# Moving a group's norm one weight unit later in the state-space stage of a decoder layer

### What is the reference?

```python
y = y.reshape(b, s, SSM_D_INNER) * jax.nn.silu(z.astype(jnp.float32))
yg = y.reshape(b, s, SSM_GROUPS, SSM_D_INNER // SSM_GROUPS)
yg = yg * lax.rsqrt(jnp.mean(yg * yg, axis=-1, keepdims=True) + NORM_EPS)
return (yg.reshape(b, s, SSM_D_INNER) * norm_g.astype(jnp.float32)).astype(z.dtype)
```

### What does the change do?

TensorE does `sum_group` behind unit 1 in place of unit 0. VectorE does `group_variance` in c = 2, behind `step(2)`, and `group_norm` in c = 3, behind `step(3)` and directly ahead of `group_lo`. ScalarE does `group_std` in c = 2, behind `step(2)`. `group_hi` and `group_lo` stay where they were, and so does all of the first group and of the "gm" stage.

```diff
             def group(g, first):          # ScalarE
                 for c in range(16):
                     step(g * 16, U + c)
-                    if c == 1 and not first:
+                    if c == 2 and not first:
                         group_std(g - 1)
...
                     if c == 1:            # VectorE
                         dve.wait_ge(xs_taps, g * 4 + 1)
                         taps(g, 2)
-                        if not first:
-                            group_variance(g - 1)
                     if c == 2 and not first:
-                        group_norm(g - 1)
+                        group_variance(g - 1)
                     if c == 3:
                         if first:
                             dve.wait_ge(lo_ready, U + c + 1 + LEAD)
                         else:
+                            group_norm(g - 1)
                             group_lo(g - 1)
                             dve.wait_ge(y_ssm_lo, g)
                         sum_to(z[:, 0:2, :], g * 4, B, block_done)
...
                     unit(g * 16, U + c, of(act1), c % 4, g * 4, B + c // 4)   # TensorE
-                    if c == 0 and not first:
+                    if c == 1 and not first:
                         sum_group(g - 1)
```

### What did one profiled run look like?

The page is one execution under the profiler, slowest core; times in us unless marked ns, Lnnn a source line. Parts: engine busy times, 40 slices in busy tenths (PEclk is TensorE's granted clock), DMA queues, the critical chain, the costliest instruction groups (busy, mean ns, idle before and its releaser), DMA issues.

```text
span 2017.3 us, 30900 instructions
## 1 busy us (share of the span) xinstructions
PE 1933.7 (96%) x10974; PEld 1677.7 (83%) x10974; DVE 1266.3 (63%) x1498; ACT 969.9 (48%) x1120; POOL 90.9 (5%) x115
## 2 busy tenths in 40 slices
PE   4999999999999999999999799999999999999795
PEld 3888888888888888888888588888888888888584
DVE  5555555666667888875555776556556655655855
ACT  3444545555445555565444444444444444444452
POOL 1000000000000111100001100000000000001011
PEclk8999999999999999999999899999999999999897
DMA  7655555555555655546555255555555655555252
GB/s 190 214 187 169 175 175 170 185 187 187 188 187 167 228 167 175 169 164 205 190 186 188 93 185 187 190 177 197 188 188 180 200 186 190 180 195 179 83 178 92
DMA packets 99536, 359.19 MB, mean 178 GB/s; under 512 B 11384, under 2 KB 11512, under 8 KB 99488
## 3 DMA queue, kind: packets, MB, share of 16 engines
q1 hardware_dynamic: 97056, 351.32, 52.6%
q0 software_dynamic: 2272, 7.12, 1.5%
q10 hardware_dynamic: 160, 0.14, 0.0%
HBM read 354.82 MB, written 3.70 MB: 178 GB/s over the span
## 4 chain that ended last, share of the span: by engine, by line
PE 90%; DVE 5%; DMA 2%; ACT 2%; issue 1%; POOL 0%; DVEq 0%; SPq 0%; ACTq 0%; POOLq 0%
PE ps L1227 58%; PE ps L1229 30%; DMA w_raw<-w_stream 2%; DVE merged L660 1%; DVE w_lo L593 1%; ACT w_hi L291 1%; DVE x_T L666 1%; DVE rs L624 1%; PE ps L1370 0%; DMA x_T<-x_in 0%; DVE ev L633 0%; DVE xs L798 0%; POOL group_sq L1184 0%; POOL group_sq L1181 0%; ACT right L304 0%
## 5 line engine op out<-in xcount | busy, mean ns | idle before, releaser
L1227 PE MATMUL ps<-act,w_hi 128*128 128x512 f32 x5008 | 1769.2, 397 | 28.6 <-DVE act L639 26.7
L1229 PE MATMUL ps<-act,w_lo 128*128 128x256 f32 x5008 | 1405.8, 281 | 0.0
L1227 PEld LDWEIGHTS ps<-act,w_hi 128*128 128x128 f32 x5008 | 943.7, 188 | 252.9 <-DVE act L639 28.5
L593 DVE TENSOR_TENSOR w_lo<-w_raw,w_hi 128x1024 fp32r<-128x1024 f32 x662 | 815.6, 1244 | 500.2 <-ACT w_hi L291 497.2
L1229 PEld LDWEIGHTS ps<-act,w_lo 128*128 128x128 f32 x5008 | 948.9, 189 | 0.2
L291 ACT ACTIVATE w_hi<-w_raw 128x1024 fp32r<-128x1024 f32 x662 | 690.2, 1055 | 533.2 <-PE ps L1229 510.6
L304 ACT ACTIVATE right<-ps 128x512 f32<-128x512 f32 x180 | 107.0, 597 | 278.1 <-PE ps L1229 277.8
L605 DVE TENSOR_TENSOR ev<-ps,right 128x512 f32<-128x512 f32 x72 | 49.7, 691 | 74.9 <-ACT right L304 74.9
L605 DVE TENSOR_TENSOR right<-ps,right 128x512 f32<-128x512 f32 x56 | 38.7, 692 | 60.1 <-ACT right L304 60.1
L1227 PE MATMUL ps<-y_sc,w_hi 128*128 128x512 f32 x128 | 45.5, 395 | 0.0
L1227 PE MATMUL ps<-y_att,w_hi 128*128 128x512 f32 x128 | 45.5, 395 | 0.0
(11 more groups left out here) (175 smaller groups left out, 774.1 us busy)
## 6 DMA issues: line engine op xcount, KB each, us to landing
w_raw<-w_stream SPq DMA_DIRECT2D x662, 512.0 KB, 3.6
a_rows<-decay_rows POOLq DMA_DIRECT2D x8, 512.0 KB, 6.8
x_T<-x_in SPq DMA_DIRECT2D x4, 512.0 KB, 6.4
out<-x_T SPq DMA_DIRECT2D x8, 256.0 KB, 2.0
bias_rows<-bias_row POOLq DMA_DIRECT2D x1, 1536.0 KB, 36.2
bias<-bias_rows POOLq DMA_DIRECT2D x1, 1024.0 KB, 8.3
p_T<-p_in POOLq DMA_DIRECT2D x1, 256.0 KB, 6.7
consts<-consts_in ACTq DMA_DIRECT2D x1, 136.0 KB, 5.6
```

What stands on the lines that cost most here:

```text
L593: dve.tensor_tensor(wlo[:, s, :], raw[:, s, :], whi[:, s, :], ALU.subtract)\
L1227: pe.matmul(out_, whi[:, s, at_:at_ + P], a.rearrange("p a t -> p (a t)"), start=first and i == 0, stop=False)
L1229: mm = pe.matmul(out_[:, T:2 * T], wlo[:, s, at_:at_ + P], a[:, 0, :], start=False, stop=last and i == len(kts) - 1)
```

### What were the times without the change?

| | us |
|---|---|
| median of 3 runs | 2015.73 |
| the three runs | 2020.38, 2015.73, 2012.24 |
| span of the profiled execution | 2017.3 |
| TensorE matmul busy | 1933.7 (96%) |
| VectorE busy | 1266.3 (63%) |
| ScalarE busy | 969.9 (48%) |
| mean granted TensorE clock | 0.984 of full |

### Faster or slower?

New time over old: 1.0016, so close to no change.

| | before | changed |
|---|---|---|
| median of 20 runs, us | 2016.27 | 2020.11 |
| lowest and highest | 2012.24, 2020.38 | 2015.83, 2022.23 |
| span of the profiled execution | 2017.3 | 2020.2 |
| three loop iterations of the state-space stage | 159.13 | 160.81 |

The changed kernel takes 1.0016 times as long (95% interval 1.001 to 1.0022), some 3 us more. That is inside the 0.5% which the prediction calls no change, but clear of 1 and on the slower side, as forecast. The wait that it aims at is gone, and the time came back on the way.

A forecast was written before the change was run, and what follows sets the result against it. TensorE, busy 96% of the span, was taken as the bound. Its 2.00 us wait per iteration would return as 3.8 behind VectorE's longer string, three iterations going from 159.1 to 161.0: 2015.73 + 1.9 = 2017.6 us, range 2012 to 2023.

The forecast's parts named there:

- the 0.5% which the prediction calls no change: Whole kernel: about 10 us, 2005.7 to 2025.8, counted as the same; chance 0.90, faster 0.05, slower 0.05.
- The all-ones matmul behind unit 1 costs no wait: TensorE, loop: GpSimd's sum is ready 0.89 us before unit 1 ends (5.66 after unit 0's start), so the 2.00 wait goes.
- the 0.35 taken: TensorE, loop: price of the all-ones matmul, 0.35 us, which stays after the move.
- Rival D: TensorE behind unit 1: the sum of squares is still late, leaving about the time of before; chance 0.03.
- VectorE's string hangs on S and gets 1.14 longer: VectorE, loop: work tied to S, unit 0's start, grows 1.14 us as the hand-over ahead of `group_lo` loses its cover.
- Rival B: VectorE, loop: it is the bound but its string gets no longer; -1.5 us, 2014.2; chance 0.10.
- Where TensorE meets it: TensorE, loop: the 2.00 wait returns as 3.8 us behind VectorE: 0.7 at unit 7, 1.8 at unit 11, 1.3 at `xdt`.
- Rival A: TensorE, loop: the stall just goes, TensorE stays the bound and 9.6 us are won, 2006.1; chance 0.12.
- Rival C: TensorE ahead of the y products: clock falls at new standstills, +7.0 us in all, 2022.7; chance 0.15.
- The rule of the Trainium skill: TensorE: many short pauses between matmul groups make the clock swing and cost throughput; by it 2022.7 us, without it 2017.6.
- +1.9: Three loop iterations: 161.0 us after against 159.1 before, put on the median of 2015.73 for 2017.6.
- The range of 2012 to 2023: Whole kernel, us: forecast range for the median, holding the forecast, Rival B, Rival C and half the run scatter, without Rival A.

The follow-up runs named there:

- e3: Changed kernel with the third set of taps put between the norm's products and `group_lo` on VectorE; median 2015.27 us, 0.9995 of before.
- e6: Kernel before with one more reciprocal of 1.75 us on VectorE behind the norm's products, loop only; median 2021.16 us, 1.003 of before.
- e2: Changed kernel with the all-ones matmul back behind unit 0, VectorE and ScalarE as changed; median 2023.18 us, 1.0037 of before.
- e4: Against e1, ScalarE's Sqrt moved behind the weight copy of `step(2)`, VectorE in the order of before; median 2010.80 us, 0.9977 of before.
- e1: Kernel before with only TensorE's all-ones matmul moved behind unit 1, other engines as before; median 2014.31 us, 0.9993 of before.
- e5: Against e4, the same order also in the gm stage for the last group; median 2008.64 us, 0.9965 of before.
- e7: Against e5, `xdt` put ahead of the second segments on VectorE (c = 8); median 2005.95 us, 0.9943 of before.

### Why was the prediction right?

- *The all-ones matmul behind unit 1 costs no wait.* Right: S + 5.66. In the stream it takes 0.24, and unit 2 behind it takes 2.97 (773.89 to 776.86), 0.14 more than the 2.83 of other units, together near the 0.35 taken. Rival D is out.
- *VectorE's string hangs on S and gets 1.14 longer.* Right, by 1.39 - 0.26 = 1.13. e3 shows the cause, by covering the hand-over again; e6 and e2 show that a longer string delays the y products, e4 that a shorter one lets them start earlier. Rival B is out.
- *Where TensorE meets it.* Idle 0.78, 1.71 and 1.07 against 0.7, 1.8 and 1.3; y products at S + 39.04 against 39.06; loop 160.81 against 161.0. For xdt the profile's idle time is 1.07, since the matmuls' ends are modelled; from unit 11 to the y products are 4.17 (802.86 to 807.03), 2.83 of it the unit. One term was a little off: from unit 3 to unit 6 a unit takes 2.77 us in the changed kernel, not 2.83, so unit 7 could have started at S + 20.0 and not 20.16. It stood still for 0.95 and not 0.7, and as VectorE sets its start, nothing else moved.
- *Rival A*, the stall just goes, is out by e1. In a kernel whose VectorE had slack ahead of unit 11 and at `xdt` it might have been right; that was not run.
- *Rival C*, the clock falls at the new standstills, is out: the clock stands at 1.00 in all three stretches of the changed kernel, while the two stretches of before with a fall show 0.97. The rule of the Trainium skill that I put beside it ("TensorE: Matmul & The Clock Gate", "A second HAM failure mode: psum-queue depth-cycling") did not apply here: three short pauses in each iteration left the clock alone, where one of 2.0 was followed by the lower clock in two of three iterations of before.
- *The size.* +1.9 was forecast, and the medians differ by 3.8, the ratio by 3.2 (2.0 to 4.4). The loop of the two profiles gives 1.7, as worked out. The step that was off is the base: I summed against a profiled execution in which the clock had fallen twice in the loop, and took its loop for the usual one. Its span also was no typical one: the changed kernel's runs are 1.7 us above their own spans (2021.95 against 2020.2), so a span of 2017.3 stands for a run of about 2019, 2.7 above the median of before. With the clock held in all iterations, as in iteration 2, the loop of before would be 3 x 52.53 = 157.6, and the changed one is 3.2 longer. The measured ratios of the eight other kernels give a second view. Each ratio and the kernel's own loop give an estimate of the usual loop of before (its loop less what the ratio says it gains or loses; for e5 and e7 less 1.1 of gain in the gm stage): 156.2 to 159.8, with a mean of 157.9. Each estimate is uncertain by 1 to 3 us, so together they lean towards 157.6 rather than 159.1, but don't show it: the clock in the loop of the other runs of before isn't recorded.
- *What the time alone proves.* Little. The range of 2012 to 2023 holds the time of before and those of rivals B and C too. It is the three waits, the place of the y products and the loop, forecast within 0.2 us, that bear the prediction out. Spans of single executions differ outside the loop as well: span less loop is 1858.2 for before, 1859.4 for the changed kernel and 1853.1 to 1859.4 over all nine.

### What carries over to other kernels?

Before moving a wait away, find what the waiting engine meets next and which string of work sets that: here TensorE's 2.0 us were slack that another engine's string, hanging on an earlier event, gave it anyway wherever the clock held. When a piece is moved in a hand-written order, look at what it had stood beside: the weight subtraction between the norm and `group_lo` covered a round trip over ScalarE, and losing that cover cost more (3.4 us in the loop, from e1 to the changed kernel) than the move won (1.7). Where two engines hand over and back, put independent work between: with that done at the Sqrt and at `group_lo`, and `xdt` brought forward, a loss of 0.16% became a gain of 0.57%.

### What did the runs show of the hardware that was not expected?

- The same standstill of 2.0 us ahead of the all-ones matmul was followed by the lower clock in 2 of 3 iterations of before, 3 of 3 of e6_filler and 0 of 3 of e2_others_only, in one profiled execution each. None of the 18 loop iterations of the other six kernels, with idle times of at most 1.7 us, shows a clock below 1.00 over its stretch. What tells the cases of 2.0 apart is open.
- A weight subtraction takes 3.39 us instead of 1.22 where GpSimd's product on `decay` runs beside it (798.71, and GpSimd from 797.50 for 3.52 us in the same trace). It is in every kernel here and adds 2.0 to 2.2 us to VectorE's string in each loop iteration; it was not varied, so that GpSimd is the cause is not shown.
- A unit is not always equally long at full clock: units 3 to 6 take 2.83 us each in iteration 2 of before and 2.77 in iteration 3 and in the changed kernel, all at a granted clock of 1.00. What sets this was not looked for.
